# A fill plan that walks the engines' programs with durations, with the transposed copies moved ahead of the exponential and the gates read from PSUM by VectorE

## The diff under test

The plan is now made by walking all four engines' programs with a duration for each operation (`run`), tracking when each bank becomes free and when each result is ready. Fills are put in while they are not far ahead of an even pace (`aim`), with more allowed where TensorE would otherwise be idle, and not where the bank is held for long. On ScalarE both evacuations and the copies of transposed weights of a step now come before its exponential. On VectorE the evacuation of the first half comes before the row maximum. A gate is no longer copied, times 0.5, from PSUM to `oT` by ScalarE; VectorE reads the bank itself, and the factor 0.5 goes into the instruction that multiplies the head's output with the gate. The diff, cut:

```diff
-    WIDE_US, TILE_US, PAIR_US, BURST_US, LAG_US = 0.866, 0.109, 0.117, 0.3, 1.0
+    WIDE_US, TILE_US, PAIR_US, BURST_US, SIGNAL_US, PE_LAG_US = 0.866, 0.109, 0.117, 0.2, 0.08, 0.17
+    AHEAD, BEHIND, NEAR, CAP = 4, (2.6, 0.0), 0, 2.4
...
-        steps, cost = plan["steps"], plan["cost"]
+    def fill_plan(plan, jobs, lead, free_banks, staged_after=()):
+        units, bursts, steps, look = (plan[n] for n in ("units", "bursts", "steps", "look"))
+        cost = plan["cost"]
...
+        aim = list(itertools.accumulate(pace))
...
+        at = dict(pe=0.0, act=0.0, dve=0.0, pool=0.0)
+        x, done = 0, 0.0
...
+        def run(engine, us, *after):
+            at[engine] = max([at[engine], *(t + SIGNAL_US for t in after)]) + us
+            return at[engine]
+
+        def bank_free(b):
+            if b not in owner:
+                return 0.0
+            what, n = owner[b]
+            if what == "unit":
+                return exped.get(n, math.inf) + SIGNAL_US
+            if (n, 0) not in act_ready:
+                return math.inf
+            return SIGNAL_US + max(act_ready[n, 0], dve_ready.get((n, 0), 0.0))
...
+        def evacuate(engine, half):
+            ready, name = (act_ready, "act") if engine == "act" else (dve_ready, "dve")
+            for j, d in (act_at if engine == "act" else dve_at).get(half, []):
+                us = jobs[j].get(name + "_us", 0.5 if engine == "act" else 0.75)
+                ready[j, d] = run(engine, us, filled[j], *([act_ready[j, d]] if engine == "dve" and (j, d) in act_ready else []))
+
...
+        def put(half, bank):
+            nonlocal x, done
+            j, m = work[x]
+            if m == 0:
+                bank_of[j] = bank
+                run("pe", 0.0, bank_free(bank) - SIGNAL_US)
+                job_after[j] = take([bank], "job", j)
+            run("pe", jobs[j]["us"])
+            spots.setdefault(half, []).append((j, m))
+            if m == jobs[j]["mm"] - 1:
+                end_job(j, half)
+            x += 1
+            done += jobs[j]["us"]
...
+        def fill(half, until):
+            s, begun = half // 2, at["pe"]
+            while x < len(work):
+                bank = may_put(s)
+                if bank is None:
+                    break
+                j, m = work[x]
+                idle = until - at["pe"]
+                held = bank_free(bank) - at["pe"] if m == 0 else 0.0
+                if due[j] > s + NEAR:
+                    if held > max(0.1, 0.5 * idle) or at["pe"] > begun + CAP:
+                        break
+                    if done > aim[s] + (AHEAD if idle > 0.4 * jobs[j]["us"] else -BEHIND[half % 2]):
+                        break
+                put(half, bank)
...
+        for s in range(-1, steps):
+            evacuate("act", 2 * s)
+            evacuate("dve", 2 * s)
+            if 0 <= s < len(units):
+                u = units[s]
+                unit_after[s] = take(range(u["bank"], u["bank"] + u["banks"]), "unit", s)
+                ready = [exped[n] if what == "unit" else max(act_ready[n, 0], dve_ready.get((n, 0), 0.0)) for what, n in unit_after[s] if what == "unit" or (n, 0) in act_ready]
+                qk[s] = run("pe", plan["scores"][s], *ready) + PE_LAG_US
+                maxed[s] = run("dve", sum(0.16 + 0.00117 * p["n"] + (0.0 if u["tr"]["bias"] else 0.1) for p in u["parts"]), qk[s])
+            if 0 <= s - 1 < len(units):
+                u = units[s - 1]
+                coefs[s - 1] = run("dve", 0.25 + (0.25 if u["tr"].get("gate") else 0.0), exped[s - 1])
+                scaled[s - 1] = run("pool", sum(0.14 + 0.00275 * p["n"] for p in u["parts"]), coefs[s - 1])
+            for after, us in staging:
+                if after == s - 2:
+                    run("pool", us)
+            here = [n for n, b in enumerate(bursts) if b["step"] == s]
+            turn = units[s - look]["groups"] if 0 <= s - look < len(units) else []
+            wants = [copied[bursts[n]["g_end"] - 1] for n in here] or ([scaled[s - look]] if turn else [])
+            fill(2 * s, max(wants, default=0.0) + SIGNAL_US)
+            evacuate("act", 2 * s + 1)
+            for n in here:
+                b = bursts[n]
+                run("pe", len(b["products"]) * (PAIR_US if b["pairs"] else 2 * TILE_US) + BURST_US, copied[b["g_end"] - 1], *([outs[b["before"] - 1]] if b["before"] else []))
+                if b["last"]:
+                    outs.append(run("dve", 0.3, at["pe"] + PE_LAG_US))
+            for grp in turn:
+                turned[grp["g"]] = run("pe", 0.06 + TILE_US * len(grp["tiles"]), scaled[s - look], copied.get(grp["g"] - 2, 0.0)) + PE_LAG_US
+                copied[grp["g"]] = run("act", 0.04 + 0.00087 * P * len(grp["tiles"]), turned[grp["g"]]) + PE_LAG_US / 2
+            if 0 <= s < len(units):
+                exped[s] = run("act", sum(0.21 + 0.00087 * p["n"] for p in units[s]["parts"]), maxed[s])
+            evacuate("dve", 2 * s + 1)
+            nxt = 0.0
+            if s + 1 < len(units) and s >= -1:
+                u = units[s + 1]
+                nxt = max([bank_free(b) for b in range(u["bank"], u["bank"] + u["banks"])], default=0.0)
+                nxt = 0.0 if nxt == math.inf else nxt
+            soon = [b for b in bursts if b["step"] == s + 1]
+            if soon and max(b["g_end"] for b in soon) - 1 in copied:
+                nxt = max(nxt, max(copied[b["g_end"] - 1] for b in soon) - (plan["scores"][s + 1] if s + 1 < len(units) else 0.0))
+            fill(2 * s + 1, nxt)
...
-        def on_act(bank):
-            nc.scalar.activation(tmp, PS[:, bank, :], ACT.Tanh, scale=0.5)
-            return nc.scalar.activation(dst, PS[:, bank, :], ACT.Copy, scale=0.5)
-        job["act"] = on_act
-        job["dve"] = lambda bank: nc.vector.scalar_tensor_tensor(out=dst, in0=tmp, scalar=1.0, in1=dst, op0=ALU.add, op1=ALU.mult)
-        job["gate"], job["lag"] = True, LAG_US + 0.6
+        job["act"] = lambda bank: nc.scalar.activation(tmp, PS[:, bank, :], ACT.Tanh, scale=0.5)
+        job["dve"] = lambda bank: nc.vector.scalar_tensor_tensor(out=dst, in0=tmp, scalar=1.0, in1=PS[:, bank, :], op0=ALU.add, op1=ALU.mult)
+        job["gate"], job["act_us"] = True, 0.5
...
@@ -880,6 +949,15 @@
 
                 for s in range(-1, steps):
                     evacuate(2 * s)
+                    evacuate(2 * s + 1)
+                    if 0 <= s - look < NU:
+                        for grp in units[s - look]["groups"]:
+                            act.wait_ge(tr_done, grp["g"] + 1)
+                            if grp["old"] is not None:
+                                act.wait_ge(pv_done, grp["old"] + 1)
+                            w = len(grp["tiles"]) * P
+                            nc.scalar.activation(pt_sb[:, grp["cell"] * P:grp["cell"] * P + w], PS[:, TP[grp["g"] % 2], 0:w],
+                                                 ACT.Copy).then_inc(ev_done, 1)
                     if 0 <= s < NU:
                         u = units[s]
                         act.wait_ge(max_done, s + 1)
@@ -890,15 +968,6 @@
                             ins = nc.scalar.activation(p_sb[:, p["p"]:p["p"] + w], part_logits(u, p), ACT.Exp, scale=-1.0,
                                                        bias=negmax[:, p["col"]:p["col"] + 1], accum_out=rowsum[:, p["col"]:p["col"] + 1])
                         ins.then_inc(exp_done, 1)
-                    evacuate(2 * s + 1)
-                    if 0 <= s - look < NU:
-                        for grp in units[s - look]["groups"]:
-                            act.wait_ge(tr_done, grp["g"] + 1)
-                            if grp["old"] is not None:
-                                act.wait_ge(pv_done, grp["old"] + 1)
-                            w = len(grp["tiles"]) * P
-                            nc.scalar.activation(pt_sb[:, grp["cell"] * P:grp["cell"] * P + w], PS[:, TP[grp["g"] % 2], 0:w],
-                                                 ACT.Copy).then_inc(ev_done, 1)
...
                     for hf in range(2):
                         nc.vector.tensor_copy(PS[:, hf, SINK:SINK + 1], sinks(0, hf)).then_inc(sink_set, 1)
                 for s in range(-1, steps):
+                    evacuate(2 * s)
                     if 0 <= s < NU:
                         u = units[s]
...
                         if sinks and u["k"] == 0 and u["i"] + 1 < PAIRS and s - 1 == max(
                                 n for n, x in enumerate(units) if x["k"] == 0 and (x["i"], x["hf"]) == (u["i"], u["hf"])):
                             nc.vector.tensor_copy(PS[:, u["hf"], SINK:SINK + 1], sinks(u["i"] + 1, u["hf"])).then_inc(sink_set, 1)
-                    evacuate(2 * s)
                     for n in bursts_at.get(s, []):
                         b = bursts[n]
                         if b["last"]:
                             at = b["k"] * P
                             dst = oT[:, tracks[b["k"]]["o_tile"] + b["i"], b["qb"] * P:(b["qb"] + 1) * P]
```

(81 more changed lines are left out.)

## The computation

```python
def even_layer(h, mem_n, pos, table, w_in, ...):
    (c_q, c_kv, k_rope, g_mla, q_swa, k_swa, v_swa, g_swa,
     q_mem, g_mem) = split_cols(h @ w_in, EVEN_SPLITS)
    o_mla = mla_attention(c_q, c_kv, k_rope, ...) * jax.nn.silu(g_mla)      # 8 heads, causal
    o_swa = banded_attention(q_swa, k_swa, v_swa, pos, table, 128, sinks) * jax.nn.silu(g_swa)
    o_mem = memory_attention(q_mem, mem_n, w_mem_kv) * jax.nn.silu(g_mem)   # 4 heads, 256 tokens
    return jnp.concatenate([o_mla, o_swa, o_mem], axis=-1) @ w_out

def odd_layer(h, mem_n, pos, table, w_in, ...):
    (q, k_cmp, v_cmp, k_slc, v_slc, k_win, v_win, g_logit, g_nsa,
     q_mem, g_mem) = split_cols(h @ w_in, ODD_SPLITS)
    o_cmp, o_slc = nsa_compressed_selected(...)      # 8 heads: 63 compressed keys; up to 16 blocks of 64
    o_win = banded_attention(..., NSA_WINDOW)        # window 512
    g = jax.nn.sigmoid(g_logit)
    o_nsa = (g[..., 0, :] * o_cmp + g[..., 1, :] * o_slc + g[..., 2, :] * o_win) * jax.nn.silu(g_nsa)
    o_mem = memory_attention(q_mem, mem_n, w_mem_kv) * jax.nn.silu(g_mem)
    return jnp.concatenate([o_nsa, o_mem], axis=-1) @ w_out

# trunk: h = rms_norm(x, norm_pre); x = x + rms_norm(layer(h), norm_post), twice
```

## Where the time went without the edit

| what | before |
|---|---|
| median of 3 runs | 1727.65 us (1725.54 to 1729.64) |
| profiled execution, its own time | 1727.56 us |
| its span | 1725.4 us |
| TensorE matmul busy | 1612.0 us (93%) |
| VectorE, ScalarE, GpSimd busy | 547.0, 609.8, 518.8 us |
| mean granted TensorE clock | 0.98 |

### Its profile

How to read it: one execution, slowest core, us unless ns; L and a number is a source line. 1 busy time by engine, 2 the same in 40 slices (tenths; PEclk the granted TensorE clock), 3 DMA queues, 4 the chain that set the end, 5 groups by cost and what they waited for, 6 DMA issues and landing times. The chain is left out here.

```text
span 1725.4 us, 21456 instructions
## 1 busy us (share of the span) xinstructions
PE 1612.0 (93%) x7536; PEld 960.4 (56%) x7536; DVE 547.0 (32%) x1698; ACT 609.8 (35%) x1601; POOL 518.8 (30%) x490
## 2 busy tenths in 40 slices
PE   6998898989899999999999997999989989999998
PEld 6564454545555555544444495656657557557443
DVE  3453434433222222211222301134335334344121
ACT  4122344534333333321111111245445435455200
POOL 0012243434423322320000100356556546556100
PEclk9999899999999999999999998999999999999999
DMA  8411000100310111041110811210010010100321
GB/s 255 105 61 37 21 11 13 22 1 0 92 44 19 31 25 26 1 141 67 49 49 33 222 31 57 54 26 13 1 38 14 2 37 14 26 13 2 123 76 70
DMA packets 110434, 82.97 MB, mean 48 GB/s; under 512 B 51392, under 2 KB 99648, under 8 KB 109920
## 3 DMA queue, kind: packets, MB, share of 16 engines
q1 hardware_dynamic: 107776, 71.82, 15.0%
q0 software_dynamic: 2384, 9.08, 1.8%
q10 hardware_dynamic: 144, 0.49, 0.1%
HBM read 68.27 MB, written 11.01 MB: 46 GB/s over the span
## 5 line engine op out<-in xcount | busy, mean ns | idle before, releaser
L691 PE MATMUL PS<-hT,w_slots 128*128 128x512 f32 x864 | 428.9, 599 | 7.8 <-DVE oT L701 4.6
L929 POOL TENSOR_SCALAR work_odd<-work_odd 128x64 f32<-128x64 f32 (+8 forms) x224 | 265.2, 1200 | 226.6 <-DVE work_odd L996 189.6
L929 POOL TENSOR_SCALAR work<-work 128x256 f32<-128x256 f32 (+7 forms) x160 | 199.8, 1250 | 372.3 <-DVE work L993 372.3
L890 ACT ACTIVATE work_odd<-PS,work_odd 128x64 f32<-128x64 f32 (+8 forms) x224 | 124.1, 557 | 212.8 <-DVE work_odd L975 192.5
L691 PEld LDWEIGHTS PS<-hT,w_slots 128*128 128x128 f32 x864 | 149.7, 192 | 74.5 <-issue 68.4
L975 DVE CUSTOM_DVE_ANT_0 PS<-PS,work_odd 128x64 f32<-128x64 f32 (+4 forms) x192 | 105.3, 559 | 253.0 <-PE PS L834 220.3
L890 ACT ACTIVATE work<-PS,work 128x257 f32<-128x257 f32 (+9 forms) x160 | 92.3, 577 | 233.6 <-DVE work L984 137.8
L1077 PE MATMUL PS<-work,oT 128*128 128x512 f32 x384 | 167.7, 597 | 0.7 <-PEq L761 0.7
L834 PE MATMUL PS<-keys,queries 128*128 128x512 f32 (+4 forms) x512 | 134.4, 385 | 1.0 <-ACT work_odd L890 1.0
L1077 PEld LDWEIGHTS PS<-work,oT 128*128 128x128 f32 x384 | 73.0, 192 | 90.5 <-issue 90.5
L900 ACT ACTIVATE work<-PS 128x256 f32<-128x256 f32 (+3 forms) x192 | 79.6, 431 | 85.3 <-PE PS L862 85.0
(11 more groups left out here) (232 smaller groups left out, 2011.2 us busy)
## 6 DMA issues: line engine op xcount, KB each, us to landing
w_slots<-w_mem_kv SPq DMA_DIRECT2D x16, 512.0 KB, 4.3
w_slots<-w_in_odd SPq DMA_DIRECT2D x13, 512.0 KB, 3.9
work<-x SPq DMA_DIRECT2D x8, 512.0 KB, 8.8
w_slots<-w_in_even SPq DMA_DIRECT2D x8, 512.0 KB, 4.3
w_slots<-w_in_even SPq DMA_DIRECT2D x16, 256.0 KB, 3.8
work<-w_out_even SPq DMA_DIRECT2D x8, 512.0 KB, 6.0
work_odd<-x SPq DMA_DIRECT2D x8, 512.0 KB, 4.4
x_scratch<-work_odd SPq DMA_DIRECT2D x8, 512.0 KB, 2.9
```

Of the source, the lines that this page charges most:

```text
L691: return nc.tensor.matmul(PS[:, bank, :], w[:, m, :], hT[:, m, cut], start=m == 0, stop=m == KT - 1)
L890: ins = nc.scalar.activation(p_sb[:, p["p"]:p["p"] + w], part_logits(u, p), ACT.Exp, scale=-1.0, bias=negmax[:, p["col"]:p["col"] + 1], ac ...
L929: ins = nc.gpsimd.tensor_scalar(cut, cut, coef[:, p["col"]:p["col"] + 1], None, ALU.mult)
```

## A guess before measuring

TensorE, busy 93% of the span, was taken to bound the kernel. From 1727.65 us, 34 us of waits (about 30 for copies, perhaps 4 for gates) went off and 12 us of new waits came on: about 1706 us, range 1686 to 1731.

## On the chip

Change in run time: -3.5%.

The kernel after took 1666.18 us (1662.35 to 1668.93, four runs) against 1726.6 us of the kernel before beside it: ratio 0.9649, 95% interval 0.9622 to 0.9676, so 60 us faster.

A forecast was written before the change was run, and what follows sets the result against it.

The forecast's parts named there:

- the first cause: Attention stages: TensorE waits because ScalarE's copies of transposed weights stand behind the exponential and gate evacuations; copies cost 41 us.
- The copies stand behind the exponential; first, they start when the transposes end: Attention stages, ScalarE: with copies first, following scores cover them; about 30 of the 41 us of copy waits go.
- Of the 10 us of waits for a gate's VectorE step perhaps 4 go: First and third attention stages: TensorE's gate waits, 5.1 and 4.6 us, shrink by perhaps 4 us of 10.
- 12 us of new waits, since the exponential is late and so are row scaling and the freeing of banks: TensorE waits elsewhere, as later exponentials delay GpSimd's row scaling and score banks, and products are placed worse: 12 us added.
- the sum: Whole kernel: 1727.65 less 34 us of removed TensorE waits plus 12 us of new ones, about 1706 us.
- The strongest way to the other side: Late exponentials carry through GpSimd to transposes three steps later: 40 us removed, 50 added, 1738 us; slower was given 0.17.

## Afterwards

### Why the prediction was wrong: the right mechanism, and a third of the gain

**The result.** 1666.18 us was measured, 1706 us forecast with 1686 to 1731 us as range. The direction and the first cause were right; the size was a third (22 us forecast, 60 us measured).

**The main cause, as the runs show it.** ScalarE copies the transposed weights out of PSUM ahead of the exponential, not behind it. Behind it, a copy whose transposes were done waited for the gate's evacuations, VectorE's gate step, the row maximum and the exponential in a row, and TensorE stood before the products with V. The order alone, with plan and gates as before, took the kernel from 1726 to 1699 us. The new plan alone, without the order, changed nothing clear of the noise (1726.4 us, ratio 0.9986, 0.9963 to 1.001). With the order undone in the kernel after, it took 1744.4 us, 78 us more, and with a plan made for the undone order still 1730.0 us. So the plan showed no gain without the order. On top of the order the gates read by VectorE brought about 0.5% (1689.6 us), VectorE's own order 0.2%, within the measurement's uncertainty, and the plan 1.3% (from 1686.0 to 1666.2 us). The gates' reading without the order was not tried by itself.

**"The copies stand behind the exponential; first, they start when the transposes end": right.** The waits for copies before products with V and transposes were 23.5 + 15.7 + 3.5 + 1.3 = 44.0 us and are 6.9 + 2.4 + 0.8 + 0.6 = 10.7 us. 33 us went, where 30 were expected. The order alone left 19.2 us of them, everything but the plan 20.7 us; the rest went only with the new plan. The rows of layer 0 in these sums are, before first:

```profile
PE PS L851 <- ACT work L900: 15.7, 14, 2.9
...
PE PS L862 <- ACT work L900: 1.3, 3, 0.8
```

```profile
PE PS L920 <- ACT work L959: 2.4, 6, 0.5
...
PE PS L931 <- ACT work L959: 0.6, 2, 0.3
```

**"Of the 10 us of waits for a gate's VectorE step perhaps 4 go": too little.** All 9.7 us went, but not because VectorE reads the bank: with that and the copies' order alone 8.8 us of them (5.1 and 3.7 us) were still there. With the gate's step also moved ahead of the row maximum on VectorE 1.1 us were left, but waits for outputs on VectorE grew from 1.7 to 4.0 us and those for copies before the products with V from 14.9 to 20.1 us, and the time hardly moved (1689.6 to 1686.0 us).

**"12 us of new waits, since the exponential is late and so are row scaling and the freeing of banks": this term was too large.** New on TensorE are 3.1 us for row scaling before transposes, from 0.8, and 4.1 us for exponentials, from 1.0: 5.4 us in all. With the order alone these two were 1.3 and 2.1 us, so a late exponential by itself cost 1.6 us. ScalarE used to stand idle for row maxima before its exponentials (the kernel before first, then the kernel after):

```profile
ACT work_odd L890 <- DVE work_odd L975: 192.5, 114, 7.7
ACT work L890 <- DVE work L984: 137.8, 86, 8.7
ACT work L890 <- DVE work L975: 91.4, 58, 6.1
```

```profile
ACT work_odd L968 <- DVE work_odd L1045: 29.5, 28, 6.3
ACT work L968 <- DVE work L1054: 25.7, 20, 7.8
...
ACT work L968 <- DVE work L1045: 11.6, 5, 7.9
```

The maxima are mostly ready by then now. ScalarE's idle time has moved in front of the copies, where it waits for transposes (85.0 + 29.1 us before, 254.3 + 175.4 us after). GpSimd's waits did not grow (372.3 to 344.9 us, and 189.6 to 179.6 us). A cost was put in because a path got longer, without asking whether that path had slack: the scaled rows are used two or three steps later.

**The step that failed: the sum priced waits only and put TensorE's busy time at no change.** The busy time fell from 1612.0 to 1595.5 us, with 7536 products in both traces. Of the 39 us by which the gain was underrated, these 16.5 us are the largest part; the new waits that did not come are 6.6 us, the gates 5.7 us, the copies 3.3 us and waits that the sum did not name 6.7 us. The main reason for the shorter busy time is the clock. The mean granted clock rose from 0.980 to 0.988; (1 - clock) x span is 34.5 us before and 20.0 us after, and busy time less that loss is 1574 to 1582 us in all eight kernels traced. In the kernel before, the granted clock fell from full to its lower level, 1.2 GHz, around the end of such a wait: it was 1.00 from 1373 to 1374 us, while TensorE waited until 1374.33 us, and 0.50 from 1375 to 1377 us, and eight products with V took 1.12 us, against 0.66 us for eight of them in the kernel after. Nine places in the stages before had a lowered clock. Eight of them go with a TensorE wait of 2.0 to 5.2 us, four of these for copies and two for a gate's step, and one with a wait of 1.0 us and shorter ones behind it; a wait of 2.84 us that ended at 1256.57 us left the clock full. So the price is a mean and not the same for every wait. The Trainium skill, "TensorE: Matmul & The Clock Gate", section "HAM oscillation — how this bites in real kernels", puts the penalty of time at the lower level at half of it, being 1 - 1.2/2.4; the eight traces agree, as their busy times come within 8 us of each other once that half, (1 - clock) x span, is taken off. Each microsecond of waiting removed went with 0.37 us less of busy time here (16.5 for 44.3), and the hint had been in the trace before, as a granted clock of 0.95 in the first attention stage (the third number from the end):

```profile
160.00:460.00 300.00, 268.79 (x1372) 152.43 (x1370) 121.89 (x284) 124.98 (x282) 121.23 (x69) 0.95 0.05 11
```

**The strongest way to the other side**, a late exponential that carries through GpSimd (1738 us), did not happen. A kernel did get slower, 1744 us, in another way: with the exponential first and the rest of the change in place.

**What stays open.** Why the kernel after with the exponential first is 18 us slower than the plan alone: they differ in the gates and in VectorE's evacuation ahead of the row maximum, which were not tried apart in that order. ScalarE waited longer for row maxima in the slower one, 553.8 against 519.0 us, which fits the evacuation delaying the maxima but does not show it. Which rule of the new plan brings its 1.3% was not tried, nor whether a plan tuned for the exponential first could win back more.

### What to carry to other kernels

An engine whose program fixes its order should first do what another engine waits for soonest, here the copy out of PSUM, and last what has steps of slack, here the exponential. In this kernel a plan of the work around it paid only once that order was right. To price a removed wait on TensorE, look at the granted clock of the same stretch: where it is below 1, the products behind the wait may run slower too, and that time can come back with the wait. To price a delay that is newly made, look for the slack of the path first, and put in little where the next user comes steps later.

### What the runs showed of the hardware

A gate step on VectorE over 128x512 takes about the same with its second operand in PSUM, 689 ns as median of 16 in the third stage, as with it in SBUF, 693 ns, while ScalarE's copy of such a tile to SBUF took 595 ns on average. The Trainium skill, "VectorE: DVE Perf Modes", section "The perf-mode tier table (the rule you actually need)", lists f32 `tensor_tensor` at 1x with operands in SBUF and at 1x with one in PSUM; the two times here, of `scalar_tensor_tensor`, another instruction with two tensor operands, agree in that PSUM made it no slower. The factor 0.5 taken along in the output's instruction (128x128, bank and `oT`) cost nothing: 286 ns after, 290 ns before.
